# Hybrid layer on eight cores: the queries' convolutions behind the first inverses, a weight wait per half, and two pooled products behind the scan

**Profiler page.** How to read it: one execution, slowest core, us unless ns; L and a number is a source line. 1 busy time by engine, 2 the same in 40 slices (tenths; PEclk the granted TensorE clock), 3 DMA queues, 4 the chain that set the end, 5 groups by cost and what they waited for, 6 DMA issues and landing times.

```text
span 1277.4 us, 16174 instructions; the slowest of 8 cores (1265.7 to 1277.4 us)
## 1 busy us (share of the span) xinstructions
PE 1228.8 (96%) x6476; PEld 1030.6 (81%) x6476; DVE 754.6 (59%) x1179; ACT 437.3 (34%) x743; POOL 179.1 (14%) x178
## 2 busy tenths in 40 slices
PE   5899999999999999999999989999999999999986
PEld 5898888888888888888888777788898887588865
DVE  5465656666565656565656595666244443247966
ACT  3454231313232222223231344425433321146753
POOL 0330010101010101010010184303111200100000
PEclk9899999999999999999999999998999999999999
DMA  6842021212121211212021311123532121899993
GB/s 207 257 117 76 28 80 33 66 38 78 34 67 34 66 49 50 66 34 76 31 75 34 120 33 36 34 66 86 190 95 98 70 67 37 260 297 295 290 295 123
DMA packets 91371, 130.59 MB, mean 102 GB/s; under 512 B 4896, under 2 KB 65952, under 8 KB 91168
## 3 DMA queue, kind: packets, MB, share of 16 engines
q1 hardware_dynamic: 89632, 127.45, 32.6%
q10 hardware_dynamic: 1664, 2.10, 0.4%
HBM read 126.91 MB, written 2.62 MB: 101 GB/s over the span
## 4 chain that ended last, share of the span: by engine, by line
PE 85%; DVE 7%; DMA 5%; ACT 1%; issue 1%; POOL 0%; SPq 0%; DVEq 0%; ACTq 0%
PE PS L778 11%; PE PS L781 11%; PE PS L780 11%; PE PS L703 8%; PE PS L704 8%; PE PS L705 8%; PE PS L1009 3%; PE PS L1063 3%; PE PS L1075 3%; PE PS L939 3%; DMA RING<-in_ffn_w_down 3%; PE PS L934 2%; PE PS L1184 2%; PE PS L1186 2%; PE PS L1185 2%; PE PS L793 1%
## 5 line engine op out<-in xcount | busy, mean ns | idle before, releaser
L778 PE MATMUL PS<-XBh,UH 128*128 128x512 f32 x616 | 240.1, 390 | 1.1 <-DVE UL L1874 1.1
L781 PE MATMUL PS<-XBh,UL 128*128 128x512 f32 x616 | 239.7, 389 | 0.0
L780 PE MATMUL PS<-XBl,UH 128*128 128x512 f32 x616 | 239.6, 389 | 0.0
L703 PE MATMUL PS<-UH,HH 128*128 128x512 f32 x352 | 137.6, 391 | 5.1 <-DVE X L1854 3.2
L1641 POOL TENSOR_TENSOR HL<-HF,HH 128x512 fp32r<-128x512 f32 x44 | 56.9, 1294 | 592.2 <-ACT HH L1336 592.2
L705 PE MATMUL PS<-UH,HL 128*128 128x512 f32 x352 | 137.0, 389 | 0.0
L704 PE MATMUL PS<-UL,HH 128*128 128x512 f32 x352 | 137.0, 389 | 0.0
L778 PEld LDWEIGHTS PS<-XBh,UH 128*128 128x128 f32 x616 | 115.6, 188 | 26.0 <-DVE UL L1874 2.2
L781 PEld LDWEIGHTS PS<-XBh,UL 128*128 128x128 f32 x616 | 115.6, 188 | 24.0
L780 PEld LDWEIGHTS PS<-XBl,UH 128*128 128x128 f32 x616 | 115.6, 188 | 23.9
L1887 DVE TENSOR_TENSOR X<-X,PS 128x512 f32<-128x512 f32 x144 | 97.2, 686 | 50.3 <-PE PS L705 48.4
(11 more groups left out here) (289 smaller groups left out, 2210.6 us busy)
## 6 DMA issues: line engine op xcount, KB each, us to landing
RING<-in_w_in SPq DMA_DIRECT2D x6, 2048.0 KB, 16.0
GR<-in_ffn_w_gate SPq DMA_DIRECT2D x22, 512.0 KB, 3.7
GR<-in_ffn_w_up SPq DMA_DIRECT2D x22, 512.0 KB, 3.5
UF<-in_ffn_w_down SPq DMA_DIRECT2D x44, 256.0 KB, 2.7
RING<-in_ffn_w_gate SPq DMA_DIRECT2D x11, 1024.0 KB, 16.4
RING<-in_ffn_w_up SPq DMA_DIRECT2D x11, 1024.0 KB, 15.6
RING<-in_ffn_w_down SPq DMA_DIRECT2D x5, 2048.0 KB, 18.2
KW<-in_xa_wk SPq DMA_DIRECT2D x4, 1024.0 KB, 10.4
```

The source lines that it names most:

```text
L703: mm(out, lh, rh, start=(i == 0), stop=False)
L778: mm(out, UH[u][:, k, :], XBh[operand][:, k, :], start=(opens and k == 0), stop=False, skip_group_check=True)
L780: mm(out, UH[u][:, k, :], XBl[operand][:, k, :], start=False, stop=False, skip_group_check=True)
L781: last = mm(out, UL[u][:, k, :], XBh[operand][:, k, :], start=False, stop=(k == 3), skip_group_check=True)
```

**Timings so far.**

| | us |
|---|---|
| median of 2 runs | 1284.21 (1280.03 and 1288.38) |
| profiled execution, own time | 1279.24 |
| its span, slowest core (core 3) | 1277.4 |
| spans of all cores | 1265.7 to 1277.4 |
| clock granted to TensorE, by core | 0.991 to 0.995 |

**Task.**

```python
x = LN1(ALPHA * x + 0.5 * (silu(x @ w_gate) * (x @ w_up)) @ w_down)
qkv, z, a, b, p, gate_dn, gate_pool = split(x @ w_in)
q, k, v = split(silu(causal_dwconv(qkv, conv_w)))        # 4 taps: the token and 3 before it
o  = gated_delta_rule(l2norm(q) * c, l2norm(k), v, g(a), sigmoid(b))
y_dn   = (rmsnorm(o) * dn_norm_w * silu(z)) @ w_dn_branch
y_pool = multiscale_pool(p) @ w_pool_branch
x = LN2(ALPHA * x + (sigmoid(gate_dn) * y_dn + sigmoid(gate_pool) * y_pool) @ w_mix_out)
x = LN3(ALPHA * x + cross_attention(x, LN_mem(mem)))
x = LN4(ALPHA * x + 0.5 * swiglu_b(x))
```

**Change tried.**

1. The last down product waits for the split down weights of one half (n) of the output columns at a time, not for both.
2. Both query units are copied out of PSUM into a buffer of their own (`RAWQ`) and no longer wait for the taps before them. VectorE makes the starting matrices of the first two inverses before both query convolutions; it then does unit 8's taps, and unit 9's one tap behind each of the levels 0 to 3 of the first pair. ScalarE applies Silu to unit 9 behind level 4. TensorE waits for all ten units only at its first product with the queries.
3. `gate3` is spread over points 39 to 51 (39 to 49 before), the first half of the pooled output product over 52 and 53 (50 to 52 before); the second half stays at 53. GpSimd multiplies both halves by the gate behind the root of the own tile's variance, not around it.

```diff
-FILL = {... "gate3": (39, 50), "pool_out0": (50, 53), "pool_out1": (53, 54)}
+FILL = {... "gate3": (39, 52), "pool_out0": (52, 54), "pool_out1": (53, 54)}
...
+        RAWQ = at("RAWQ", [P, 2, 2, TAIL + P], F32, "GUl", 2 * 2048)
...
 # TensorE, down_and_norm
-                pe.wait_ge(w_lo, down_pos(j, 1, 1) + 1)
...
                         for n in range(2):
+                            if i == 0:
+                                pe.wait_ge(w_lo, down_pos(j, n, 1) + 1)
...
 # TensorE, event
                 elif kind == "values":
-                    pe.wait_ge(conv_out, ALL_OUT)
+                    pe.wait_ge(conv_out, VALUES_OUT)
...
                 elif kind == "own_products":
+                    pe.wait_ge(conv_out, ALL_OUT)
...
 # ScalarE
-                act.wait_ge(conv_done, w + 1)
                 if h is not None:
+                    act.wait_ge(conv_done, w + 1)
                     op(RAW[...], banks, ACT.Copy).then_inc(unit_read, 1)
                 else:
-                    op(RAW[:, :, HALO + OWN * P - TAIL:HALO + SEQ], banks[:, :, 0:TAIL + P], ACT.Copy)...
+                    op(RAWQ[:, w % 2, :, :], banks[:, :, 0:TAIL + P], ACT.Copy)...
...
-            for w in range(6, len(PROJECT) - 1):
+            for w in (6, 7):
                 conv_in_out(w)
                 for e in FIRST_EVENTS[w]:
                     event(*e)
-            conv_in(len(PROJECT) - 1)
+            for w in (8, 9):
+                conv_in(w)
             first_inverses(0)
-            conv_to_place(len(PROJECT) - 1)
+            conv_to_place(8)
             for p in range(NT // 2):
+                if p == 1:
+                    act.wait_ge(conv_out, ALL_OUT)
...
+                    if (p, lv) == (0, 4):
+                        conv_to_place(9)
...
 # GpSimd
-            pool_gated(0)
             pool.wait_ge(sem("own_var"), 1)
             inverse_root(RNO[:, :], SSO[:, 1, :]).then_inc(sem("own_rstd"), 1)
-            pool_gated(1)
+            for n in range(2):
+                pool_gated(n)
...
 # VectorE
-            for w in range(6, len(PROJECT)):
-                if w == len(PROJECT) - 1:
-                    for t in range(2):
-                        first_inverse(t)
+            for w in (6, 7):
                 conv(w)
                 for e in FIRST_EVENTS[w]:
                     event(*e)
+            for t in range(2):
+                first_inverse(t)
+            conv(8)
             v.memset(ST[:, :, :], 0.0).then_inc(sem("state"), 1)
...
+                    if p == 0 and lv < CONV_K:
+                        conv(9, [lv])
```

More of the change, by code:

```diff
@@ L67 @@
 U_END = U_QKV + len(PROJECT)
-KEYS_OUT, ALL_OUT = 2 + 4, 2 + len(PROJECT)
+KEYS_OUT, VALUES_OUT, ALL_OUT = 2 + 4, 2 + 8, 2 + len(PROJECT)
 Q_MEM, Q_X = 0, 2 * MT
@@ L203 @@
 FILL = {"z": (2, 9), "p01": (9, 12), "p23": (12, 16), "gate0": (16, 23), "gate1": (23, 30), "gate2": (30, 37),
-        "pool_map": (38, 39), "gate3": (39, 50), "pool_out0": (50, 53), "pool_out1": (53, 54)}
+        "pool_map": (38, 39), "gate3": (39, 52), "pool_out0": (52, 54), "pool_out1": (53, 54)}
 F = {name: i for i, name in enumerate(FILL)}
@@ L1407, in conv_in @@
                     split_gu(S_QKV + n + 2, n % 2)
-                act.wait_ge(conv_done, w + 1)
                 banks = PS[:, 2 * (w % 2):2 * (w % 2) + 2, :]
                 if h is not None:
+                    act.wait_ge(conv_done, w + 1)
                     op(RAW[:, :, HALO + h * HALF:HALO + (h + 1) * HALF], banks, ACT.Copy).then_inc(unit_read, 1)
                 else:
-                    op(RAW[:, :, HALO + OWN * P - TAIL:HALO + SEQ], banks[:, :, 0:TAIL + P], ACT.Copy).then_inc(unit_read, 1)
+                    op(RAWQ[:, w % 2, :, :], banks[:, :, 0:TAIL + P], ACT.Copy).then_inc(unit_read, 1)
             def conv_to_place(w):
@@ L2021, in _, with conv @@
             chain(v.memset(RAW[:, :, 0:HALO], 0.0))
-            def conv(w):
+            def conv(w, taps=range(CONV_K)):
                 dve.wait_ge(unit_read, U_QKV + w + 3)
@@ L2027, in conv @@
                 first, width = (h * HALF, HALF) if h is not None else (OWN * P, P)
-                for k in range(CONV_K):
+                for k in taps:
                     if k:
@@ L2032, in conv @@
                         start = HALO - CONV_K + 1 + k + first
-                        src = RAW[:, c, start:start + width]
+                        if h is None:
+                            src = RAWQ[:, w % 2, c, TAIL - CONV_K + 1 + k:TAIL - CONV_K + 1 + k + P]
+                        else:
+                            src = RAW[:, c, start:start + width]
                         chunk = SLOT_COL[n] // P + c
@@ L2042, in conv @@
                             ins.then_inc(tap, 1)
-                ins.then_inc(conv_done, 1)
+                if CONV_K - 1 in taps:
+                    ins.then_inc(conv_done, 1)
             conv(0)
```

**Outcome.** New time over old: 0.9919, so faster.

| | before | changed |
|---|---|---|
| median of all runs, us | 1293.87 (1278.20 to 1444.45, 20 runs) | 1275.96 (1271.34 to 1381.35, 21 runs) |
| ratio of the undisturbed runs | | 0.9919, 95% interval 0.9883 to 0.9956 |
| profiled execution, own time | 1279.24 | 1276.28 |
| its span, slowest core | 1277.4 (core 3) | 1274.5 (core 7) |
| mean of the eight cores' spans | 1272.3 | 1267.8 |

The changed kernel is faster, by 0.8% in this comparison and by less than 2% in any case. A later comparison, beside two variants, gave 0.9945 (0.9923 to 0.9967), which is 7.0 us of 1277.18; the lowest runs of the first are also 6.9 us apart.

The account below looks back on a forecast made before the run. TensorE or the chain through it was taken as the bound, the weight stream behind the scan. Gains 1.1 + 3.6 + 0.9 less 1.8 made 3.8 us off 1284.2: 1280.4 us, range 1274 to 1287.

Parts of the forecast that it names:

- Order at the first inverses: First inverses: without unit 8's taps ahead of the starting matrices, the second reaches TensorE some 2.1 us earlier.
- Clock at the first inverses: First inverses: TensorE's clock fell to 0.50 behind idle time; with that mostly gone, half the possible gain counted, 1.5 us.
- 3 us at most: First inverses: upper limit on what about 6.5 us of TensorE's clock at 0.50 cost.
- Last down product: Last down product: TensorE, released by the fourth split weight piece, would then wait for GpSimd's low part; gain 1.1 us.
- moves up 1.1 us: Behind the last down product: LN1, which VectorE paces, starts 1.1 us earlier.
- Taps out of the way: First pair of inverses: unit 9's taps, split over four levels, lie in VectorE's free time.
- Pooled products: Inverse levels lose one 0.9 us piece, a gain; TensorE's twelve passes behind the last scan step, not eight, cost 1.8 us.
- the whole weight stream behind it moves: Behind the last scan step: the xa_wq load is issued 1.8 us later and all later weight loads move with it.
- The rival forecast: Clock falls anyway, taps delay VectorE's part of each level about 0.5 us, later stream paid fully: about 1286 us; no separate chance.

**Why the prediction was right in its main point and off in its sizes.**

Measured: 1275.96 us at the median, with ratios of 0.9919 (0.9883 to 0.9956) and, in a later comparison, 0.9945 (0.9923 to 0.9967). The forecast was 1280.4 us within 1274 to 1287, a gain of 3.8 us; the later comparison, 7.0 us, is nearly twice that, and the first, some 10 us, nearly three times. That the time fell within the range says little: the forecast stood on a median of two executions 8 us apart, and the eight fastest executions of the kernel before took 1278.2 to 1283.2 us, which is within the range too. What can be judged is the mechanism and the sizes of its parts.

**The main cause.** The reordering of the query convolutions at the first pair of inverses. Run alone on the kernel before, it gave 0.9955 (0.9939 to 0.9970), 5.7 us, where the whole change gave 7.0 us beside it, and on another chip 3.8 us (1.6 either way) in the mean span of the four cores that kept their clock. In its traces and in those of the changed kernel VectorE makes the first starting matrix 2.34 us earlier against the end of the last projection, and the stretch from there to the first piece of the z product falls from a mean of 16.40 us to 14.36. The forecast named both halves of this mechanism.

**Order at the first inverses: forecast 2.1 us, found 2.34 us.** VectorE did unit 8's taps ahead of the starting matrices; without them they are ready while TensorE still turns the matrices L, so it turns all of them without a pause.

**Clock at the first inverses: forecast 1.5 us, found 2.0 us in the mean.** TensorE's granted clock fell to 0.50 (1.2 GHz) behind its idle time there on five of eight cores, and those took 17.3 to 18.8 us for the stretch where the three that kept it took 14.27. After the change all eight keep it and take 14.36. That this is the clock and not only VectorE's lateness was shown with the kernel before and small products put into the idle time, nothing moved: 15.04 us on all eight cores, clock 1.00, although that filling itself delayed a turn by 0.9 us. At the end of the program this gain was too small to be seen (0.4 us less, 1.4 either way). The forecast took half of "3 us at most" for a loss that was all removed and was larger on one core. The Trainium skill ("TensorE: Matmul & The Clock Gate", section "HAM oscillation — how this bites in real kernels") prices time at the half clock at half of itself. By that rule, core 1 with 6.8 us at 0.50 would lose 3.4 us, an estimate, and core 2 with 10.2 us would lose 5.1. The trace agrees within 0.3 us on core 1 (17.4 less 14.3 us is 3.1) and within 0.6 us on core 2 (18.8 less 14.3 is 4.5).

**Last down product: forecast 1.1 us, found 1.4 us and another 0.4 us in LN1.** The forecast had the product wait for one half of the split weights and then for GpSimd's low part, and so it does on all eight cores. The term that missed is "moves up 1.1 us": it was read from one core. In the mean the product starts 1.59 us instead of 2.98 us behind the last high-part pass of the last weight product. On cores 0, 5 and 6 the longer idle time before it (2.1 to 2.7 us, 1.4 to 1.9 on the others) also had cost the clock, and LN1 took 43.2 us there against 42.0 elsewhere; the profile's slowest core did not show it. With the wait per half alone no core fell to 0.50 at that place. Its gain by itself, 1.6 us with an interval of 1.7 either way, is not clear of the noise at the end.

**Taps out of the way: right.** Unit 9's taps, one behind each level, cost next to nothing: ahead of the first piece of z the stretch takes 14.36 us where cores at the full clock took 14.27 before, and from there to the second pair, and through the second and third pairs, all lengths are those of before to 0.01 us.

**Pooled products: the cost was charged where none could be measured.** The change moved pieces of the pooled products from the fourth pair of inverses behind the scan. The forecast took 0.9 us off for one piece less in the pairs; it was 0.55. It charged 1.8 us because the load of the cross-attention's query weights (xa_wq), and the weight stream behind it, would start later. The load did start 1.72 us later against the scan, and the dn product, the output product of the delta-rule branch, 0.91 us. But the changed kernel with its pooled products put back had 0.9944 (0.9925 to 0.9964) where the changed kernel had 0.9945. The step "the whole weight stream behind it moves" is thus not shown to reach the end, nor shown not to: the intervals are some 2.5 us either way, and the stretch from the dn product to the end took 177.2 and 179.0 us in two executions with the same code there.

**The sum.** With stage lengths the gains are 1.39 + 0.44 + 2.34 + 2.04 + 0.55 = 6.76 us, where the forecast had 5.6; less 0.91 they leave 5.85 us by the dn product, where the forecast charged 1.8 and left 3.8. So of the 2.05 us between the two, 1.16 are gains taken too small and 0.89 is the charge. The rival forecast, about 1286 us through a clock that falls all the same and taps that delay each level, did not occur: no core's clock fell at either place, and no level grew by more than the 0.09 us above.

**What to carry to other kernels.**

Where TensorE waits for short work of another engine, look at what that engine does just before it in program order, and move there what nobody needs yet: 2.4 us of taps stood ahead of two starting matrices. Price the idle time by the clock behind it too, and look at every core for it, as cores of one program lose it at different places or not at all. When a piece is moved behind a serial stretch, look at which load waits for its buffer; here that load came 1.7 us later without an effect that could be measured, so a cost in a bandwidth-bound tail is a question to test and not a sum to subtract.

**What the runs showed of the hardware.**

- Eight cores with the same program and idle times of TensorE equal to 0.04 us at the inverses (1.37 and 0.67 us) do not all lose the clock: five of eight fell to 0.50 in the kernel before, and with the wait per half alone two of the six whose clock was not held at 0.81 there. In the kernel before they stayed at 0.50 for 6.8 us (four cores) or 10.2 us (core 2).
- Where the clock stays at 1.00, each stage from the end of LN1 to the last scan sum has the same length on all cores and in all runs of the same code to some 0.06 us, so they resolve differences of 0.1 us, where the time of the slowest core has an interval of some 2 to 5 us either way: each core reaches the end of the first FFN at another time (719.4 to 727.9 us in the changed kernel), and the stretch from the dn product to the end took 178.6 to 184.6 us by core in that execution.
- VectorE's product over 4 columns took 1.15 us beside a GpSimd product of 1.26 us in both kernels, where its like just before took 0.16 us. Moving GpSimd's first product behind the root left this as it was, as it then ran at that very moment. From the changed kernel, core 7:

```profile
1084.17 0.16 DVE L2217 SCALAR_TENSOR_TENSOR SSO<-SSO,RN 128x4 f32<-128x4 f32 x1
...
1085.96 1.26 POOL L1793 TENSOR_TENSOR POOL_OUT<-POOL_OUT,GATES 128x512 f32<-128x512 f32 x1
1086.10 1.15 DVE L2222 SCALAR_TENSOR_TENSOR RNO<-RNO,RN 128x4 f32<-128x4 f32 x1 [0.98 <-POOL RNO L1664]
```
